# Branch products of five feature tiles in the first batch of the delta stage, their gates on POOL, and the stage's loads issued group by group

### What is the reference?

```python
gates = sigmoid(pg).reshape(B, T, N_BRANCHES, D_MODEL)
merged = (gates[:, :, 0] * (o_a @ w_branch_a)
          + gates[:, :, 1] * (o_b @ w_branch_b)
          + gates[:, :, 2] * (o_c @ w_branch_c))
x = x + merged @ w_out
u = rmsnorm(x, norm_ffn) @ w_up        # then depthwise convolution, SiLU gate, w_down
```

### What does the change do?

Ahead, FEARLY is 3: the B and C products of feature tiles 3 to 7 (x = 0 to 4, three products each) are made inside the first batch of stage_delta, two behind each `level_z` and one behind each `level_w`. ScalarE copies each tile's pair from PSUM to a new SBUF tensor `held`, POOL multiplies it by the gates of B and C and adds the two. stage_delta_finish makes these products for tiles 0 to 2 alone, `branch` makes only the three A products, and `merge` of tiles 3 to 7 is one gate multiplication of 138 columns and one addition. On the SyncE queue the four loads of `wb` go first, with the quarter of tiles 2 and 3 ahead, then x; each load of `wo` waits for one more finished group (`wf`), and the window copies follow the fourth, sixth and eighth of these.

```diff
@@ build
+                g.held = right("held", [P, KT - FEARLY, 2, W])
+FEARLY = 3
+        g.held_done = lambda eng, f: eng.wait_ge(s["hd"], f - FEARLY + 1)
@@ stage_delta, sync
             eng.dma_start(g.g2[:, :], a["g2"]).then_inc(s["g2"], 16)
+            for q in (1, 2, 3, 0):
+                eng.dma_start(g.wb[:, :, 2 * q * P:2 * (q + 1) * P], a["wbr"][:, :, 2 * q * P:2 * (q + 1) * P]).then_inc(g.s_b[q], 16)
             eng.dma_start(g.x1[:, :, :], a["xT"][:, :, W0:T]).then_inc(s["x1"], 16)
-            for q in range(KT // 2):
-                eng.dma_start(g.wb[:, :, 2 * q * P:2 * (q + 1) * P], a["wbr"][:, :, 2 * q * P:2 * (q + 1) * P]).then_inc(g.s_b[q], 16)
             for t in range(KT):
+                eng.wait_ge(s["wf"], t + 1)
                 eng.dma_start(g.wo[:, t], a["w_out"][t]).then_inc(g.s_out[t], 16)
-            for gi in range(3):
-                eng.dma_start(g.o[f"w{gi}"], a[f"win{gi}"][NQ:P * DILS[gi], :]).then_inc(g.stored, 16)
+                if t % 2 and t > 1:
+                    gi = t // 2 - 1
+                    eng.dma_start(g.o[f"w{gi}"], a[f"win{gi}"][NQ:P * DILS[gi], :]).then_inc(g.stored, 16)
@@ stage_delta, gpsimd
+            for x in range(KT - FEARLY):
+                eng.wait_ge(s["fe"], x + 1)
+                eng.wait_ge(s["gs"], FEARLY + x + 1)
+                eng.tensor_tensor(g.held[:, x], g.held[:, x], g.gate[:, 1:3, FEARLY + x, :], ALU.mult).then_inc(s["hm"], 1)
+                eng.wait_ge(s["hm"], x + 1)
+                eng.tensor_tensor(g.held[:, x, 0], g.held[:, x, 0], g.held[:, x, 1], ALU.add).then_inc(s["hd"], 1)
@@ stage_delta, tensor
+            early = [(x, i, k) for x in range(KT - FEARLY) for i in (1, 2) for k in range(3 - i)]
+            def others(n):
+                for _ in range(min(n, len(early))):
+                    x, i, k = early.pop(0)
+                    if (i, k) == (1, 0):
+                        eng.wait_ge(g.s_b[(FEARLY + x) // 2], 16)
+                        if x >= 2:
+                            eng.wait_ge(s["fe"], x - 1)
+                    o, at = BRANCH_AT[i] + k, (FEARLY + x) * P
+                    mm = nc.tensor.matmul(g.ps[:, (7, OB)[x % 2], (i - 1) * W:i * W], g.wb[:, o, at:at + P], g.branches[:, o, :], start=(k == 0),
+                                          stop=(k == 2 - i))
+                    if i == 2:
+                        mm.then_inc(s["fd"], 1)
...
                         for gi in BATCHES[m]:
                             level_z(gi, l)
+                        others(2)
                         piece()
                         for gi in BATCHES[m]:
                             level_w(gi, l)
+                        others(1)
                         piece()
@@ stage_delta, scalar
+            def hold(x):
+                eng.wait_ge(s["fd"], x + 1)
+                nc.scalar.copy(g.held[:, x].rearrange("p i n -> p (i n)"), g.ps[:, (7, OB)[x % 2], 0:2 * W]).then_inc(s["fe"], 1)
...
+                        if m == 0 and l > 2:
+                            hold(l - 3)
...
+                if m == 0:
+                    hold(LEVELS - 2)
@@ stage_delta_finish, tensor
-        for f in range(2, NHELD):
+        for f in range(2, FEARLY):
             others(f)
@@ stage_dense, tensor, branch(f)
-                for i in ((1, 2, 0) if f >= NHELD else (0,)):
-                    for k in range(3 - i):
-                        if f == 0:
-                            g.oa_done(eng, k)
-                        o = BRANCH_AT[i] + k
-                        mm = nc.tensor.matmul(g.ps[:, BRANCH_BANK[f], i * W:(i + 1) * W], g.wb[:, o, f * P:(f + 1) * P], g.branches[:, o, :],
-                                              start=(k == 0), stop=(k == 2 - i))
+                for k in range(3):
+                    if f == 0:
+                        g.oa_done(eng, k)
+                    mm = nc.tensor.matmul(g.ps[:, BRANCH_BANK[f], 0:W], g.wb[:, k, f * P:(f + 1) * P], g.branches[:, k, :], start=(k == 0), stop=(k == 2))
@@ stage_dense, vector, merge(f)
+                if f >= FEARLY:
+                    V_.tensor_tensor(part[:, f % 2, 0, :], gate[:, 0, f, :], g.ps[:, BRANCH_BANK[f], 0:W], ALU.mult).then_inc(s["m"], 1)
+                    eng.wait_ge(s["m"], f + 1)
+                    g.held_done(eng, f)
+                    V_.tensor_tensor(m2[:, f, :], part[:, f % 2, 0, :], g.held[:, f - FEARLY, 0, :], ALU.add).then_inc(s["mix"], 1)
+                    return
```

More of the change, by code:

```diff
@@ L1560 @@
 RING = 4
+FEARLY = 3
+BRANCH_AT = (0, 3, 5)
+BRANCH_BANK = (4, 3, 2, 1, 0, 4, 3, 2)
+NHELD = 5
 BLOCKS = tuple((e, h, slice(HD * e + BLOCK * h, HD * e + BLOCK * h + BLOCK)) for e in range(2) for h in range(2))
@@ L1586, in stage_delta @@
         names = ("gs", "ti", "zi", "tp", "tk", "pr", "cp", "z", "ze", "pl", "lv", "tr", "wf", "y", "ye", "u", "ue",
-                 "sm", "se", "o", "oe", "chain", "g2", "lg", "x1")
+                 "sm", "se", "o", "oe", "chain", "g2", "lg", "x1", "fd", "fe", "hm", "hd")
         s = {n: g.sem(f"dl_{n}") for n in names}
@@ L1779, in seq_u @@
                         eng.wait_ge(s["oe"], out_no[u])
+                    else:
+                        eng.wait_ge(s["fe"], KT - FEARLY)
                     t0, x = u * C - R0, r_at(u)
@@ L1978, in _ @@
                     piece()
-BRANCH_AT = (0, 3, 5)
-BRANCH_BANK = (4, 3, 2, 1, 0, 4, 3, 2)
-NHELD = 5
 def stage_delta_finish(g, block):
```

### What does the profiler show before the change?

The page is one execution under the profiler, slowest core; times in us unless marked ns, Lnnn a source line. Parts: engine busy times, 40 slices in busy tenths (PEclk is TensorE's granted clock), DMA queues, the critical chain, the costliest instruction groups (busy, mean ns, idle before and its releaser), DMA issues. The chain is left out here.

```text
span 711.6 us, 18189 instructions; the slowest of 8 cores (696.0 to 711.6 us)
## 1 busy us (share of the span) xinstructions
PE 650.6 (91%) x7938; PEld 607.0 (85%) x7938; DVE 312.4 (44%) x758; ACT 233.9 (33%) x468; POOL 138.3 (19%) x237
## 2 busy tenths in 40 slices
PE   3899898999999999988878789999987999999996
PEld 3889888899999986666778689999976999999995
DVE  2821125144434234659774242556643625555301
ACT  4620104243535156333343222334322132333211
POOL 1886412411213130000001000000000013443100
PEclk9999999999999999999996585799999999999999
DMA  8967514310101256322229910000000879998830
GB/s 220 283 169 219 150 60 125 117 57 31 60 31 60 92 185 183 98 76 93 103 98 309 280 32 2 4 5 4 5 4 7 242 248 268 292 284 258 267 101 33
DMA packets 36631, 91.66 MB, mean 129 GB/s; under 512 B 5364, under 2 KB 13172, under 8 KB 36504
## 3 DMA queue, kind: packets, MB, share of 16 engines
q1 hardware_dynamic: 33848, 81.25, 37.2%
q0 software_dynamic: 2560, 8.39, 4.1%
q10 hardware_dynamic: 144, 0.85, 0.3%
HBM read 88.93 MB, written 4.28 MB: 131 GB/s over the span
## 5 line engine op out<-in xcount | busy, mean ns | idle before, releaser
L182 PE MATMUL ps<-pj_xl,pj_wh 128*128 128x344 f32 (+6 forms) x392 | 130.5, 333 | 17.9 <-DVE pj_xl L837 13.3
L183 PE MATMUL ps<-pj_xh,pj_wh 128*128 128x344 f32 (+6 forms) x392 | 125.6, 320 | 0.0
L184 PE MATMUL ps<-pj_xh,pj_wl 128*128 128x344 f32 (+6 forms) x392 | 125.4, 320 | 0.0
L182 PEld LDWEIGHTS ps<-pj_xl,pj_wh 128*128 128x128 f32 x392 | 75.8, 193 | 23.1 <-issue 17.7
L176 POOL TENSOR_TENSOR pj_wl<-ring,pj_wh 128x512 fp32r<-128x512 f32 x42 | 56.0, 1337 | 150.2 <-ACT pj_wh L732 150.0
L2157 PE MATMUL ps<-de_n,de_wt 128*128 128x138 f32 x704 | 83.3, 280 | 0.0
L2157 PEld LDWEIGHTS ps<-de_n,de_wt 128*128 128x128 f32 x704 | 83.2, 189 | 0.0
L183 PEld LDWEIGHTS ps<-pj_xh,pj_wh 128*128 128x128 f32 x392 | 75.9, 194 | 0.5 <-issue 0.2
L184 PEld LDWEIGHTS ps<-pj_xh,pj_wl 128*128 128x128 f32 x392 | 75.9, 194 | 0.0
L732 ACT CAST pj_wh<-ring 128x512 fp32r<-128x512 f32 x42 | 25.7, 617 | 104.1 <-PE ps L184 82.1
L1714 PE MATMUL ps<-dl_tu,dl_tz 64*64 64x32 f32 (+1 forms) x1020 | 42.8, 238 | 5.9 <-issue 2.8
(11 more groups left out here) (328 smaller groups left out, 1122.6 us busy)
## 6 DMA issues: line engine op xcount, KB each, us to landing
de_wt<-in_w_up SPq DMA_DIRECT2D x44, 512.0 KB, 6.0
ring<-in_w_in SPq DMA_DIRECT2D x52, 256.0 KB
de_wt<-in_w_down SPq DMA_DIRECT2D x16, 512.0 KB, 5.0
bkv<-in_w_in SPq DMA_DIRECT2D x12, 512.0 KB, 3.4
ring<-in_w_in SPq DMA_DIRECT2D x12, 512.0 KB, 3.4
wo<-in_w_out SPq DMA_DIRECT2D x8, 512.0 KB, 15.9
aa<-in_xT SPq DMA_DIRECT2D x6, 516.0 KB, 10.4
wb<-in_wbr SPq DMA_DIRECT2D x4, 768.0 KB, 9.9
```

The source lines that it names most:

```text
L182: nc.tensor.matmul(out, wh, xl, start=start, stop=False)
L183: nc.tensor.matmul(out, wh, xh, start=False, stop=False)
L184: return nc.tensor.matmul(out, wl, xh, start=False, stop=stop)
```

### How fast was the old version?

| | |
|---|---|
| time, median of 3 runs | 714.38 us (707.98 to 725.53) |
| time of the profiled execution | 713.4 us |
| its span, slowest core (core 6) | 711.6 us |
| spans of the 8 cores | 696.0 to 711.6 us |
| mean granted TensorE clock, core by core | 0.946 to 0.962 of full speed |
| PE busy, slowest core | 650.6 us (91%) |
| DVE, ACT, POOL busy | 312.4, 233.9, 138.3 us |
| stage_delta and its finish, slowest core | 372 to 552 us |
| products and merging before the output projection | 552 to 562 us |

### What was expected?

TensorE was taken to set the end nearly everywhere, VectorE between branch A and the output projection. Terms: -2.5 + 4 - 5.5 - 2.5 = -6.5 us, about 707.5 us, lowered to 706.5 us; range 698 to 714.

### What happened to the run time?

Slower: a run takes 1.4% more time than it did.

The changed kernel is slower: 724.85 us median against 717.6 us in the runs that stood beside it, and a ratio of 1.014 (95% interval 1.008 to 1.020), so about 10 us. In the profiled execution the slowest core's span is 723.2 us; the mean of the eight spans went from 703.4 to 715.1 us.

What follows compares the result with a forecast made beforehand.

Steps and rivals of the forecast that it cites:

- The merges shrink and give 2.5 us: Between branch A and output projection, VectorE limits: five of eight merges shrink, the last ends about 2.5 us earlier.
- The six products that leave the finish filled a wait and are worth nothing: Finish stage: the six products leaving it only filled a wait there, so removing them gains nothing.
- 15 products cost 4 us in the first batch: First batch: 15 added products, 3.6 us at full clock or 7.2 at half, partly in idle time; 4 us on path.
- The stops for "issue" in the first batches go, with 2 to 3 us more by the clock, 8 us in all: First batches, DMA full: 4 to 7 us of TensorE stops gone, 2 to 3 us more by a clock returning sooner.
- The loads, once spread, cost nothing where they land: `wo` and window copies spread over the groups leave only `wb` and x on the first batch; no later cost counted.
- The strongest way to the other side: Stops follow bytes loaded, not crowding; clock stays low, 15 products cost 7.2 us, -2.5 behind: about 719 us; no separate chance.

### Why was the prediction wrong?

The forecast was 706.5 us, 1.1% faster; the measured ratio is 1.014. The main cause of the slowdown is the place of the window copies: issued behind the fourth, sixth and eighth finished group, the last one, 2 MB from DRAM to DRAM, runs while the last of the stage's five batches (numbered 0 to 4) works. With the three copies put back at the start of the stage, and all else of the change kept, the stretch from the stage's start to the first output tile took 183.8 us, against 195.3 changed and 184.2 before; the last batch 36.1, against 45.5 and 34.6. With the 2 MB copy alone left late the last batch took 42.2 us. Times by batch are means over eight cores of one profiled execution; the finish is the normalisation of branch A behind the last batch, and merging goes from there to the first output tile.

- **The merges shrink and give 2.5 us: half right.** They gave 1.0 us on average (merging went from 12.5 to 11.5 us; 9.4 on one core, 12.1 on five). The count of VectorE operations was right, as 9.4 us, 3.1 under before, is what they take where TensorE keeps its clock. It mostly did not, see the next point.
- **The six products that leave the finish filled a wait and are worth nothing: wrong.** They kept TensorE busy. Without them it idles 3.2 us over finish and merging instead of 2.4, the granted clock there falls from 1.00 to a mean of 0.85, and the products behind take longer. With the copies at the start and these six made again, their results unread, merging took 9.4 us on all eight cores, against a mean of 11.0 without them.
- **15 products cost 4 us in the first batch: nearly right.** With the same loads the first batch took 32.7 us without them (cores 0 to 3) and 37.6 with them: 5 us. At 1.2 GHz they take 7.1 us (0.47 us each by the timeline), so idle time took in two. With the old order of loads they cost only 1.8 us there.
- **The stops for "issue" in the first batches go, with 2 to 3 us more by the clock, 8 us in all: right in size.** The new loads alone took batches 0 and 1 from 72.7 to 64.2 us (cores 0 to 3). The clock gave its part in batch 1 (0.84 to 0.90 with the whole change), not in batch 0, where it stayed at 0.59 though TensorE now idled 1.3 us instead of 8.2.
- **The loads, once spread, cost nothing where they land: this step failed.** The prediction summed what leaves the first batches and never put a price on where it arrives. Batch 3 took 4.3 us and the last batch 10.9 us more, 15.2 in all, against 3.3 us gained in the first two batches and 1.0 in merging. Putting the copies back took 10.7 of the 15.2 away, and the other 4.5 came with the loads of `wo`: with these issued by the end of batch 1, batches 3 and 4 were back near their old times. In the last batch TensorE stood still 4.8 us for "issue" on average (9.8 on core 0, in one stop), where it had not stood at all, and ran at a mean clock of 0.73 instead of 0.95. Idle time rose by 3.4 us; the other 7.5 us are the same matmuls at the lower clock.
- **The strongest way to the other side was in the wrong place.** It had the stops follow the bytes loaded, but in the first batches, with all products at the low clock, and came to 719 us.

The parts do not simply add up. The new load order alone gave a ratio of 0.999, its gain in front eaten up behind; the early products alone 0.996; both together 1.014. Part of the difference is in the first batch, where the products cost 5 us instead of 1.8 once the stops are gone. Another part is in the last batch, which took 41.2 us with the new loads alone and 45.5 with the products too. Whether the products lengthen the stops there or the two executions differ by chance is open: the cores of the first lie between 38.2 and 44.7 us, those of the second between 40.3 and 51.6.

Why a stop costs more at the end: in the first batch TensorE was at the low clock anyway, and a stop cost its own length. The new loads alone took 4.4 us of stops out of it, and it became 4.6 us shorter (cores 0 to 3). In the last batch the clock had been at 0.95, and on core 0 a stop of 9.8 us was followed by 24 us at 0.53, where it had been at 1.00. The Trainium skill, "TensorE: Matmul & The Clock Gate", section "What's actually happening", says that the low level is the default and that activity is what lifts it; the trace agrees in the finish (0.69 in the idle window, 1.00 with six products in it), and does not show it in the first batch, where a busy share of 97% stood beside 0.59.

What the stops are, by all that the rows show: TensorE waits for its own instructions. It halts inside a run of equal matmuls and no engine owes it anything. In the 9.8 us stop a 16 KB packet of instructions ran only when a 65 KB packet of the copy had ended after 6.7 us, and TensorE went on 1.5 us behind it. The 123 stops over 0.8 us in this stage of all eight kernels profiled all end 0.9 to 1.7 us behind the end of such an instruction packet, where such packets come about 5 us apart. That the instruction packet queued behind the copy's on one DMA engine is read from times that join to 0.01 us, as the trace doesn't name the engine. The Trainium skill, "Runtime: NRT & Kernel Launch", section "Instruction fetch mechanics", says that an engine fetches its program while it runs, in 16 KiB blocks by a DMA queue of its own, at a cost that is mostly hidden. The page of the profile agrees with the blocks (63 packets, 1.03 MB on queue 8); with a 2 MB copy under way the cost was not hidden, as 9.8 us show. The Trainium skill, "DMA: Bandwidth & Descriptors", section "Queues, rings and completion order", has each DMA engine take turns between queues a whole packet at a time; the instruction packet between two of the copy's 65 KB packets agrees, though no run here changed their size.

Open are the rest of batch 3 and the size of the loss on one core. With wo's loads in batch 3, stops of 1 to 3 us went with one core at a clock of 0.66 to 0.69 for the batch and 40 to 42 us long in four of five kernels; in the three kernels with no load there no core took over 31.2 us. The kernel before had such a core too, in batch 1, where its loads were: 42.4 us at 0.66 with 2.0 us of stops. Which core it strikes, and whether the early products have a part in it (the kernel with the new loads alone had 34.5 us at most), isn't known.

### What carries over to other kernels?

Moving a transfer out of a crowded stretch is half a plan: price it where it lands, by asking at what clock TensorE runs there. Here a large DRAM to DRAM copy cost more behind than in front, where the clock was low anyway. A wait for "issue" in the midst of equal matmuls, just behind a late packet on the instruction queue, is a sign that a transfer holds up the engine's program; a look at the clock behind it tells its real price. Products that fill a wait may be worth their place for the clock alone.

### What did the runs show of the hardware that had not been expected?

- One 2 MB copy, 15.1 us from issue to landing, held TensorE for 9.8 us at a stretch while it waited for no engine, and 24 us at a granted clock of 0.53 followed. It went in 65 KB packets, one of which took 6.7 us ahead of a 16 KB packet of instructions. With single loads of 0.5 MB under way the stops were about 1 to 2 us.
- All 123 stops of over 0.8 us ended 0.9 to 1.7 us behind the end of a 16 KB instruction packet.
- A wait of TensorE in the finish of 3.19 us instead of 1.78 ahead of the A products was enough to take the clock from 1.00 on all cores to 0.80 to 0.89 over finish and merging on most of them.
- The clock stayed at 0.59 over a whole first batch of 37 us at 97% busy, while batch 2 of the same kernel, 98% busy, had 0.96.
